# Third query-weight chunk kept on chip, in half of the descriptor memory of GpSimd's DMA queue

**Trace summary.** How to read it: one execution, slowest core, us unless ns; L and a number is a source line. 1 busy time by engine, 2 the same in 40 slices (tenths; PEclk the granted TensorE clock), 3 DMA queues, 4 the chain that set the end, 5 groups by cost and what they waited for, 6 DMA issues and landing times.

```text
span 3150.1 us, 31791 instructions
## 1 busy us (share of the span) xinstructions
PE 2666.5 (85%) x9136; PEld 1454.0 (46%) x9136; DVE 2222.2 (71%) x5841; ACT 1235.5 (39%) x3735; POOL 1242.9 (39%) x1071
## 2 busy tenths in 40 slices
PE   7669898898978989789887898889898898987777
PEld 6535454454535545355453454445454454532222
DVE  5498756978479765797659875698756977477544
ACT  3134434354333533335333453334433354333333
POOL 1033443334433444333443344334443334434774
PEclk9779999999989999899998999989998999989999
DMA  6289999999999999999999999989999999999998
GB/s 243 76 318 417 401 419 392 382 407 403 420 386 372 413 402 402 412 381 407 412 420 357 403 402 420 415 344 421 402 419 391 381 405 392 407 369 382 420 420 369
DMA packets 170272, 1212.98 MB, mean 385 GB/s; under 512 B 20592, under 2 KB 20592, under 8 KB 24688
## 3 DMA queue, kind: packets, MB, share of 16 engines
q0 software_dynamic: 147456, 1073.81, 84.3%
q1 hardware_dynamic: 22640, 137.15, 10.8%
HBM read 1208.78 MB, written 2.10 MB: 384 GB/s over the span
## 4 chain that ended last, share of the span: by engine, by line
PE 41%; DVE 32%; DMA 14%; issue 6%; ACT 4%; POOL 3%; DVEq 0%; SPq 0%; POOLq 0%; ACTq 0%
PE acc L980 26%; DMA ring<-uv,eidx 13%; DVE ring L1484 10%; PE ps L776 6%; PE ps L784 4%; DVE arena L1395 4%; POOL ring L530 3%; DVE arena L1388 3%; DVE big L1401 2%; DVE mix L1310 1%; DVE big L1450 1%; DVE arena L1452 1%; DVE big L1448 1%; PE ps L865 1%; PE ps L851 1%
## 5 line engine op out<-in xcount | busy, mean ns | idle before, releaser
L980 PE MATMUL acc<-ring,diag 128*128 128x512 f32 x4096 | 1962.8, 631 | 366.5 <-ACT diag L730 365.9
L530 POOL DMA_INDIRECT ring<-uv,eidx x1024 | 1234.0, 1205 | 1884.8 <-PE acc L980 1525.2
L1484 DVE CUSTOM_DVE_ANT_0 ring<-xp,ring 128x1024 f32<-128x1024 f32 x1024 | 1221.6, 1224 | 641.2 <-DMA ring<-uv,eidx 634.3
L980 PEld LDWEIGHTS acc<-ring,diag 128*128 128x128 f32 x4096 | 797.1, 201 | 1432.3 <-issue 870.0
L722 ACT ACTIVATE gel<-dots 128x1 f32<-128x1 f32 x1024 | 205.1, 200 | 1074.8 <-DVE dots L1484 1074.3
L730 ACT ACTIVATE diag<-ident,acts 128x128 f32<-128x128 f32 x1024 | 411.2, 402 | 69.5 <-PE acc L980 37.2
L724 ACT ACTIVATE acts<-gel,gates 128x1 f32<-128x1 f32 x1024 | 301.6, 295 | 33.2
L776 PE MATMUL ps<-wr,xT 128*128 128x256 f32 (+3 forms) x1536 | 298.9, 349 | 10.5 <-ACT xT L571 5.8
L776 PEld LDWEIGHTS ps<-wr,xT 128*128 128x128 f32 x1536 | 259.7, 193 | 62.6 <-issue 23.9
L784 PEld LDWEIGHTS ps<-xT,wr 128*128 128x128 f32 x1280 | 151.5, 196 | 25.0 <-issue 15.2
L784 PE MATMUL ps<-xT,wr 128*128 128x128 f32 x1280 | 153.5, 279 | 9.0 <-ACT xT L571 5.8
(11 more groups left out here) (254 smaller groups left out, 1369.7 us busy)
## 6 DMA issues: line engine op xcount, KB each, us to landing
wr<-w_all SPq DMA_DIRECT2D x96, 1024.0 KB, 9.1
ring<-uv,eidx POOLq DMA_INDIRECT x1024, 11.4
wr<-w_all SPq DMA_DIRECT2D x8, 1056.0 KB, 12.5
wr<-w_all SPq DMA_DIRECT2D x16, 512.0 KB, 7.8
wr<-w_all SPq DMA_DIRECT2D x8, 640.0 KB, 8.1
kept<-w_all SPq DMA_DIRECT2D x4, 1024.0 KB, 28.0
pmat<-mats SPq DMA_DIRECT2D x2, 1408.0 KB, 15.8
prow<-rows SPq DMA_DIRECT2D x2, 1252.0 KB, 12.3
```

Of the source, the lines that this page charges most:

```text
L530: nc.gpsimd.indirect_dma_start(out=ring[:, s * 2 * D:(s + 1) * 2 * D], out_offset=None, in_=uv[:, :], in_offset=bass.IndirectOffsetOnAxis( ...
L980: last = T.matmul(acc[:, n * 512:(n + 1) * 512], diag[:, d * P:(d + 1) * P], ring[:, a:a + 512], start=False, stop=False, skip_group_check ...
L1484: V_.tensor_tensor_reduce(out=u_row, in0=xp[:, :], in1=u_row, scale=1.0, scalar=0.0, op0=ALU.mult, op1=ALU.add, accum_out=dots[:, s:s + 1] ...
```

**Starting point.**

- median of 3 runs: 3152.22 us (3147.09 to 3153.74)
- profiled execution, its own time: 3151.83 us
- its span: 3150.1 us, granted TensorE clock 0.943 of full speed
- busy: PE, PEld, DVE, ACT, POOL: 2666.5, 1454.0, 2222.2, 1235.5, 1242.9 us
- DMA: 1212.98 MB, mean 385 GB/s
- DMA queue of GpSimd: 1073.81 MB, 84.3% of 16 engines' span
- DMA queue of SyncE: 137.15 MB, 10.8%
- chain that ended last, by engine: PE 41%, DVE 32%, DMA 14%, issue 6%, ACT 4%, POOL 3%
- the same by line, the largest: PE acc L980 26%, DMA ring 13%, DVE ring L1484 10%

**Reference program.**

```python
for l in range(DEPTH):                      # DEPTH = 2
    proj = rmsnorm(x, norm1_g[l]) @ w_in[l]         # 10 weight chunks
    ...                                             # four token mixers
    x = x + mix @ w_out[l]                          # 4 chunks of 256 columns
    x = x + peer_ffn(rmsnorm(x, norm2_g[l]), p_w_q[l], p_sub_keys[l], p_u[l], p_v[l])

def peer_ffn(x, w_pq, sub_keys, u_emb, v_emb):
    q = (xt @ w_pq).reshape(t, PEER_HEADS, 2, PEER_HALF)   # 4 query chunks of 256 columns
    ...                                             # top 16 of 128*128 experts, for 8 heads
    a = jnp.einsum('tkd,td->tk', u_emb[eb], xb)     # eb: 128 experts of each token
    act = jax.nn.gelu(a) * gb
    return jnp.einsum('tk,tkd->td', act, v_emb[eb])
```

**Patch.** Two numbers change. The memory that each SBUF partition sets aside for the descriptors of GpSimd's DMA queue is set to 8192 bytes (16384 where nothing is given). `KEPT` goes from 2 to 3: the second query chunk (chunk 15) is loaded once for each layer into `kept`, which grows by 8192 bytes for each partition, and `STREAMED` goes from 16 to 15. The comparisons `u is 0` become `u == 0`, which builds the same program.

```diff
 WSLOTS = 3
-KEPT = 2
+KEPT = 3
 STREAMED = NW - KEPT
...
-    nc = bacc.Bacc("TRN2", target_bir_lowering=False, num_devices=1)
+    nc = bacc.Bacc("TRN2", target_bir_lowering=False, num_devices=1, dynamic_dma_scratch_size=8192)
```

More of the change, by code:

```diff
@@ L449, in load_weights @@
                 for c in range(first, end):
-                    if u is not 0 or c >= WSLOTS:
+                    if u != 0 or c >= WSLOTS:
                         sp.wait_ge(chunk_done, nth(u, NW, c + 1 - WSLOTS))
@@ L539, in later_indices @@
             def later_indices(u):
-                if u is not 0:
+                if u != 0:
                     pool.wait_ge(eidx_ready, nth(u - 1, 2, 2))
@@ L799, in in_Q @@
             def in_Q(u):
-                if u is 0:
+                if u == 0:
                     pe.wait_ge(tables, 3)
@@ L991, in close @@
             def close(u):
-                if u is not UNITS + 1:
+                if u != UNITS + 1:
                     pe.wait_ge(x_done, u)
```

**Outcome.** New time over old: 0.9952, so close to no change.

The change makes the kernel faster: 3133.49 us median of 5 runs (3131.91 to 3137.81) against 3147.94 us of the kernel before (5 runs, 3147.09 to 3153.74). The ratio is 0.9952, 95% interval 0.9938 to 0.9966, so 14.5 us or 0.5% less. The profiled execution took 3137.81 us (span 3136.1 us), the slowest of the five.

What follows compares the result with a forecast made beforehand. The prediction took the 16 DMA engines' capacity as the bound. Six removed loads at 1.7 to 2.5 us give 10 to 15 us, and it took 13 us off: 3139 us, range 3129 to 3149.

Steps and rivals of the forecast that it cites:

- one load is worth 2.5 us, six times: Output-projection stretch, DMA full: each removed load of 1.049 MB at 419 GB/s saves 2.5 us, six times 15.0 us.
- a freed gap may turn TensorE-bound: Output-projection stretch: a gap without its load may be bound by PE at 10.8 us, saving 1.7 us instead of 2.5.
- the earlier kept loads cost up to one chunk's time in the first unit: First unit: loading the kept chunk earlier may cost one chunk's time, 2.5 us.
- what bounds the kernel is what the 16 DMA engines can carry: Whole unit: DMA share 0.98 at 400 GB/s; output-projection stretch: 1.01 at 419 GB/s; gathers queue for bandwidth.
- the halved descriptor memory is harmless: GpSimd's DMA queue: halved descriptor memory holding back gathers was held unlikely, as rows show GpSimd waiting for nothing of the sort.
- The forecast's strongest case for slower: Halved descriptor memory delays each of 1024 gathers 0.02 us, adding 21 us, about 3160 us; held unlikely, slower overall 0.07.

**Why the prediction was right in time and wrong in what bounds the kernel.**

**The main cause.** The kernel is 14.5 us faster because one 1024 KB weight load no longer runs in the stretch between the mixers and norm 2, where it competed with the expert gathers. In that stretch TensorE works off four experts and a weight chunk in 10.32 us, while the DMA engines, at 420 GB/s, need 12.5 us for four gathers and a chunk. The ring of 8 gathers runs short, and TensorE waits at its end for experts that VectorE gets only every 2.5 us. In one unit the DMA moved 22.3 MB there in 53.0 us before, and 21.1 MB in 50.7 us after, at a granted TensorE clock of 1.00 in both. Summed over seven units the stretch fell from 373.9 to 358.7 us, by 15.2 us, while the two spans differ by 14.0. With the same load put back in its old place, read by nobody, the kernel took 3151.4 us, ratio to before 1.0006 (0.9994 to 1.0017): the gain was gone, and the stretch took 372.4 us.

**Near in size, and lucky in the sum: one load is worth 2.5 us, six times.** This was 1.049 MB at 419 GB/s. It measured 15.2 / 7 = 2.2 us. The count was off by one: the forecast took six units, but the load leaves the stretch in the first unit of layer 2 as well, since it then comes with the kept group at the layer's start. Six times 2.5, and seven times 2.2, are nearly the same sum, 15.0 and 15.2; that the two misses cancel is luck.

**Right in kind, off in size: a freed gap may turn TensorE-bound.** The forecast gave 1.7 instead of 2.5 us for this, from a gap that costs TensorE 7.0 + 3.7, about 10.8 us. That gap and the window that gave 419 GB/s were taken from the query stretch behind norm 2 and called output projection, and the sum adds busy times that overlap. In the output stretch a gap costs TensorE 10.32 us from start to start, so 12.5 - 10.3 = 2.2 us can be freed, which is what was measured. The rate is the same in both stretches, 419 to 420 GB/s. With no weights streamed in six units the stretch stopped at 50.0 us, TensorE busy 49.3 of them, so of 53.4 us (373.9 / 7) about 3.4 can be had. The first load took 2.2 of these. Leaving out one more took the stretch to 50.2 us a unit and the time to 0.9930 of before (0.9913 to 0.9947): 7 us more, half of what the first gave.

**Possible, not settled: the earlier kept loads cost up to one chunk's time in the first unit.** The part ahead of the first experts took 170.9 us instead of 168.3. In the other kernels with three kept chunks it took 169.7 to 171.2 us, in the two others with two 168.0 and 170.4 us, one execution each. The 2.6 us fit, but the spread leaves it open.

**Wrong: "what bounds the kernel is what the 16 DMA engines can carry".** This step rested on a DMA share of 0.98 at 400 GB/s over a whole unit. With seven chunks of the projections and mixers left out in six units of the kernel before, 38.7 MB less, the time stayed: ratio 1.0002 (0.9992 to 1.0012). With no streamed weights at all in those units, 85.9 MB less than after, it fell by 16 to 18 us only, in one run. By bytes alone it would have been 205 us. A unit's rate fell from 398 to 364 GB/s, by 9%, its share from 0.98 to 0.93, by 5%, and its time from 373.2 to 369.4 us, by 1%. The Trainium skill, Perfetto Trace Analysis, section Identifying the Most-Contended Engine, has the DMA judged by its throughput and not by occupancy. This case agrees in that 0.93 of occupancy stood beside 364 GB/s. But the rate alone does not name the bound either. The mean of 400 GB/s over a unit was no limit for the unit, and the query stretch at 420 GB/s took 47.4 us with all loads and 47.3 with none. What made the output stretch dear is that TensorE waited for gathers at its end. The unit's end and start, from the key scores to the next latents, also fell without weights, by 11.0 us in seven units. The forecast came out because the removed load lay in the output stretch.

**Right: the halved descriptor memory is harmless.** Alone it gave 0.9996 (0.9985 to 1.0008), with gathers landing after 11.0 us (11.4 before). The forecast's strongest case for slower, 0.02 us on each of 1024 gathers, did not come. The Trainium skill, DMA: Bandwidth & Descriptors, sections The descriptor swizzle and Terms, has 9 read and 9 write descriptors of 16 bytes on each engine for 1 MiB to 128 partitions. The trace agrees on the nine: 147456 packets in 1024 gathers on 16 engines. An estimate by that page: 8 gathers in flight fill 72 x 16 bytes on each engine and side, 1.2 KB beside the 8 KB of a partition.

**Open.** The same extra load issued at the start of projections and mixers took 3142.7 us, ratio 0.9984 (0.9974 to 0.9994). More than half of the gain was lost, though in the one profile the stretch before norm 2 kept all of its own (355.2 us in seven units). Leaving loads out of projections and mixers gains nothing, yet adding one costs 8 to 10 us. The profile is of the fastest of twelve executions, 3136.9 us, and shows no loss, so where the time goes was not found. That the place of a load decides its price is shown for the stretch before norm 2 and for the loads left out; for this added load it holds in part only.

**What to carry to other kernels.**

Before pricing bytes, cut the trace at program marks and ask in each stretch whether the engine that ends it waits for data while the DMA runs at its full rate; a full rate alone is no sign. Bytes that share such a stretch are the first to price. Here 6.3 MB in the right place were worth 14.5 us, and 38.7 MB left out of the wrong one nothing. An added load elsewhere need not be free. And read the next limit at once (TensorE's 50.0 us against 51.2): it tells that a fourth kept chunk can give only half as much again. Check by the trace's marks which stretch a window lies in, and take the cost of a gap from start to start, as busy times overlap.

**What was not expected of the hardware.**

A DMA share of 0.93 with 364 GB/s, beside 0.98 with 398: the share fell by about half as much as the bytes. In the output stretches read above the rate was 417 to 421 GB/s, whether 3 weight loads or 2 ran beside the gathers; only with no streamed weights did it fall to 382. By that rate a load is worth at most 1.049 MB / 420 GB/s = 2.5 us. Measured were 2.2 us, as TensorE's own work then fills the stretch. The query stretch, at 420 GB/s too, did not get shorter by more than 0.1 us when its weight loads were left out.
